# Buffers of one decoder trunk kernel in another order in the on-chip memory, and the last LayerNorm root on another engine

## The chip, the cores and the metric

The kernel runs on one core of one Trainium2 chip. The metric is the device time of one execution in microseconds (us); the median of three runs stands for a kernel. The core has a matrix engine (TensorE, in the profile PE for its matmuls and PEld for the loads of their stationary operand), VectorE (DVE), ScalarE (ACT), GpSimd (POOL), SyncE (SP, which only starts transfers here), and sixteen DMA engines. All of them work beside each other and wait for each other only through semaphores. All buffers of the kernel named below lie in the on-chip memory SBUF: 128 partitions, and in each partition a stretch of bytes. Where in that stretch a buffer lies is the first thing that the change alters. Matmul results go to eight PSUM banks, which the change doesn't touch.

## The reference, cut to what matters

A two-layer trunk on 512 positions of 1024 numbers. Per layer:

```
h = x * (1 + sc1) + sh1                      # sc, sh, gt: from a conditioning vector
y = mixer(h)                                 # projection, two groups of attention heads, output projection w_o
x = layer_norm(ALPHA * x + (1 + gt1) * y)
h = x * (1 + sc2) + sh2
y = (silu(h @ w_gate) * (h @ w_up)) @ w_down
x = layer_norm(ALPHA * x + (1 + gt2) * y)    # layer_norm divides by the root of the variance + 1e-5
```

D_FF, the inner width of the second half, is 2816 = 22 blocks of 128. The four tiles of 128 positions are named t = 0 to 3. The `layer_norm` of layer 1's second half writes the output.

## The kernel before, in words

**Splitting.** Every weight matrix comes from memory in pieces of 128 x 1024 numbers (92 per layer) into a ring of four slots, `w_raw`. ScalarE writes a shortened copy `w_hi` (`convert` and `feed`, lines 1278 and 1432), VectorE the rest, `w_lo = w_raw - w_hi` (lines 1538 and 1957). The data side is split in the same way, into `hT_hi`, `hT_lo` (the transposed h) and `gu_hi`, `gu_lo` (the product of gate and up). Each product then is three matmuls: high by high, high by low, low by high (`split_product`, lines 629 to 631, and `fresh_piece`, lines 691, 692 and 696, for the first tile of a piece).

**The stages of a layer**, in TensorE's order: the input projection (h stationary, weights moving), attention, the output projection (h stationary, weights moving), gate and up of a first group of 12 blocks (`gate_up`: weights stationary, h moving), `down` of that group (`gu_hi` and `gu_lo` stationary, weights moving), and gate, up and down of the other 10 blocks. A piece of `down` is 24 matmuls of 512 moving columns (4 tiles x 2 blocks x 3 products), a piece of gate or up 24 too (8 blocks x 3). TensorE's order is written out by hand; it waits on `hi_ready`, `lo_ready` and the flags of the tiles. SP starts the load of a piece into a slot when VectorE has taken the low half of the piece before it there.

**The places in SBUF.** `sb` takes buffers one behind the other, in the order in which the lines stand (128 to 163 and 167 to 200). Two groups share one region, because they are not alive together: attention's buffers (`pq`, `pk`, `v_b`, `v_a`, `wi`, `qT`, `kiT`, `kT`, `scores`, `pT`; 66,176 bytes per partition) and those of gate, up and down (`gu_hi`, `gu_lo`, `silu_g`, `gu`, `ztmp`; 59,392 bytes). Before, this region is the last. Offsets per partition in bytes, from the first buffer on, added up from the sizes:

| buffer | before | after |
|---|---|---|
| `gu_hi`, `gu_lo` (in the shared region) | 145,792 to 194,944 | 0 to 49,152 |
| `w_hi`, `w_lo` | 16,384 to 49,152 | 66,560 to 99,328 |
| `hT_hi`, `hT_lo` | 65,536 to 98,304 | 99,328 to 132,096 |
| `w_raw` | 0 to 16,384 | 132,096 to 148,480 |
| `xs` (the rows x) | 49,152 to 65,536 | 148,480 to 164,864 |
| the rest, from `scratch` on | 98,304 to 145,792 | 164,864 to 212,352 |

**The end of the kernel.** For each tile VectorE finishes the sum (`residual`, lines 1793, 1796, 1801), takes mean and variance (`moments`, lines 1807 and 1808, which write the variance to `rs_in`), and then `output_tile` (lines 1817 to 1832): two operations on half a row each, `(x - mean) * g` (line 1823), and two more, `x * root + b` (line 1830). The reciprocal root comes from GpSimd (`rsqrt`, line 476, a power of -0.5), which waits for `rs_asked` and raises `rs_done`; line 1830 waits for it. SP then sends each half row out (line 452). ScalarE has nothing to do after its last weight piece.

Of the kernel before, what the change touches and what calls it, by code (L numbers as in the profile page):

```python
# [8 lines left out]
F32R = mybir.dt.float32r  # L9
# [4 lines left out]
P = 128  # L14
D_MODEL, SEQ, DEPTH = 1024, 512, 2
HD = 64
HEADS = 8
# [99 lines left out]
def build_trunk(nc, x, c_col, positions, inv_freq, weights, w_ada, b_ada, b_gate, ln_col, ln_row, sinks, g_col, out):  # L117
    with ExitStack() as ctx:
        def sb(name, shape, dt=F32, on=ctx):
            return on.enter_context(nc.sbuf_tensor(name, shape, dt))  # L120

        def sem(name):
            return ctx.enter_context(nc.semaphore(name))
# [1 line left out]
        bank = [ctx.enter_context(nc.psum_tensor(f"bank{i}", [P, 512], F32)) for i in range(8)]  # L125


        w_raw = sb("w_raw", [P, RING, PW])
        w_hi = sb("w_hi", [P, RING, PW], F32R)
        w_lo = sb("w_lo", [P, RING, PW], F32R)  # L130
        xs = sb("xs", [P, T, D_MODEL])
        hT_hi = sb("hT_hi", [P, KD, SEQ], F32R)
        hT_lo = sb("hT_lo", [P, KD, SEQ], F32R)
        scratch = sb("scratch", [P, PW])
        ada_w = sb("ada_w", [P, RING, PW])
        ada_acc = sb("ada_acc", [P, 2, PW])
# [25 lines left out]
        top8 = sb("top8", [P, T, 8])  # L162
        exp_first = sb("exp_first", [P, 1])


        with ExitStack() as att:
            pq = sb("pq", [P, 2, T, 512], on=att)
            pk = sb("pk", [P, T, 256], on=att)

            v_b = sb("v_b", [P, T, P + HD], on=att)  # L170
            v_a = sb("v_a", [P, T, P + HD], on=att)
            wi = sb("wi", [P, T, HEADS], on=att)
            qT = sb("qT", [P, 2, PAIRS, SEQ], on=att)
            kiT = sb("kiT", [P, SEQ], on=att)


            kT = sb("kT", [P, 2, KV_HEADS, SEQ], on=att)
            scores = sb("scores", [P, SC_W], on=att)
            pT = sb("pT", [P, PT_RING, 512], on=att)

        prob = pq[:, 1]

        y = pk[:].rearrange("p t n -> p (t n)").rearrange("p (b n) -> p b n", b=2)
# [8 lines left out]
        first_ada += [pT[:, 2 * n:2 * n + 2, :].rearrange("p a s -> p (a s)") for n in range(2)]  # L192
        first_ada += [pq[:, 0, 2 * n:2 * n + 2, :].rearrange("p a s -> p (a s)") for n in range(2)]
        first_ada += [pk[:].rearrange("p t n -> p (t n)"), g_row[:]]
        with ExitStack() as ffn:
            gu_hi = sb("gu_hi", [P, FG[0], SEQ], F32R, on=ffn)
            gu_lo = sb("gu_lo", [P, FG[0], SEQ], F32R, on=ffn)
            silu_g = sb("silu_g", [P, 2, SEQ], on=ffn)
            gu = sb("gu", [P, 2, SEQ], on=ffn)
            ztmp = sb("ztmp", [P, HALF], on=ffn)  # L200


        raw_in = [sem(f"raw_in{i}") for i in range(RING)]
# [45 lines left out]
        av_done = sem("av_done")  # L249
        rs_asked = sem("rs_asked")  # L250
        rs_done = sem("rs_done")
        y_ready = sem("y_ready")
        y_transposed = sem("y_transposed")
        yT_hi = sem("yT_hi")
# [102 lines left out]
        def rs_index(l, r):  # L357
            return 16 * l + r
# [100 lines left out]
        def _(pool):  # L459
# [99 lines left out]
            for l in range(DEPTH):  # L559
                if l == 0:  # L560
                    ada_fetch(2 * KD + 4 + RING)
                    pool.wait_ge(tables_ready, 1)
                if l == 0:
                    ada_fetch(3 * KD + 4)
                else:
                    for t in range(T):
                        rope(l, 0, t)
                pool.wait_ge(roped, at_roped(l, 0, T - 1))
                for g in range(KV_HEADS):
                    other = slice((1 - g) * HD, (2 - g) * HD)  # L570
                    nc.gpsimd.memset(kT[other, :, g, :], 0.0).then_inc(keys_zeroed, 1)
                    pool.wait_ge(keys_zeroed, 2 * l + g + 1)
                if l == 0:
                    pool.wait_ge(small_in, 16 * 4)
                if l == 0:
                    ada_fetch(ASIDE_FROM + RING)
                for t in range(T):
                    rope(l, 2, t)
                for t in range(T):
                    rope_keys(l, t)  # L580
                for i in range(64 + LAG_ROOT):
                    if i in ASIDE_AT and l == 0:
                        ada_fetch(ASIDE_FROM + RING + ASIDE_AT.index(i) + 1)
                    if i in ROPE_AT:
                        rope(l, 4, ROPE_AT.index(i))
                    if i == ROPE_AT[-1]:
                        pool.wait_ge(roped, at_roped(l, 4, T - 1))
                        pool.dma_start(scratch[:], b_gate[2 * l].to_broadcast([P, D_MODEL])).then_inc(gate_in[0], 16)
                    if (i - LAG_ROOT) % 8 == 7 and i > LAG_ROOT:
                        rsqrt(l, (i - LAG_ROOT) // 8)  # L590
                    if i in AFFINE_AT and l > 0:
                        affine(2 * l, AFFINE_AT.index(i))
                    if i in GAIN_AT:
                        gain(l, GAIN_AT.index(i))
                    if i in WO_AT:
                        gained_low_half(l, WO_AT.index(i))
                if l == 0:
                    ada_fetch(5 * KD + RING)
                ln_rows(2 * l + 1)
                for t in range(T):  # L600
                    rsqrt(l, 8 + t)
                if l == 0:
                    base = 5 * KD + RING
                    with pool.Fori(0, FG[0] // 2) as i:
                        for j in range(KD):

                            pool.wait_ge(ada_used, i * KD + (base + j - RING + 1))
                            pool.dma_start(ada_w[:, j % RING, :], w_ada[i + (base + j) // KD, (base + j) % KD])\
                                .then_inc(ada_in[j % RING], 16)
                    fetched[0] = base + KD * FG[0] // 2  # L610
                    ada_fetch(6 * DEPTH * KD)
                ln_rows(2 * l + 2)
                for t in range(T):
                    rsqrt(l, 12 + t)


# [648 lines left out]
        def _(act):  # L1265
# [197 lines left out]
            for l in range(DEPTH):  # L1463
                for c in range(2):
                    if c == 1:
                        convert(l, C0P[2] + 2)
                    for t in range(T):
                        if (l, c) != (0, 0):
                            evacuate(l, c, t)
                        if c == 0 and t == 1:  # L1470
                            convert(l, C0P[1] + 2)
                    convert(l, C0P[c + 1] + 3 + c)
                for t in range(T):
                    copy_q(l, 0, t)
                convert(l, C0P[3] + 1)
                copy_keys(l, 1)
                for n in range(6):
                    for h in range(4):
                        relu(l, n // 2, 4 * (n % 2) + h)
                    if n == 0:  # L1480
                        convert(l, C0P[3] + 2)
                    elif n <= T:
                        evacuate(l, 2, n - 1)
                convert(l, C0P[4] + 3)
                for t in range(T):
                    evacuate(l, 3, t)
                for t in range(T):
                    copy_q(l, 2, t)
                convert(l, C0P[4] + 4)
                nc.scalar.activation(exp_first[:], ident[:, 0:1], ACT.Exp)  # L1490
                copy_keys(l, 3)
                attention(l)
                for t in range(T):
                    convert(l, WO_P + 4 + t + 1)
                for t in range(2):
                    build_h(2 * l + 1, t, 0, 0)
                convert(l, GU_P[0] + 3)
                for t in range(2, T):
                    build_h(2 * l + 1, t, 0, GU_P[0] + 4)
                feed(l, 0)  # L1500

                act.wait_ge(h_lo, at_tile(2 * l + 1, T - 1))
                act.wait_ge(h_hi, at_tile(2 * l + 1, T - 1))
                act.dma_start(scratch[:], b_gate[2 * l + 1].to_broadcast([P, D_MODEL])).then_inc(gate_in[1], 16)
                convert(l, GU_P[1] + 4)
                feed(l, 1)
                convert(l, NP)
                if l + 1 < DEPTH:
                    for t in range(2):
                        build_h(2 * l + 2, t, 4, 0)  # L1510
                    convert(l + 1, 3)
                    for t in range(2, T):
                        build_h(2 * l + 2, t, 4, 4)

# [2 lines left out]
        def _(dve):  # L1519
# [297 lines left out]
            def output_tile(t):  # L1817
# [3 lines left out]
                for half in range(2):  # L1821
                    cols = slice(half * HALF, (half + 1) * HALF)
                    m = nc.vector.scalar_tensor_tensor(out=xs[:, t, cols], in0=xs[:, t, cols],
                                                       scalar=mean_var[:, t, 0:1], in1=g_row[:, cols],
                                                       op0=ALU.subtract, op1=ALU.mult)
                step(m)
                dve.wait_ge(rs_done, r + 1)
                for half in range(2):
# [361 lines left out]
```

## Time and profile before

| | us |
|---|---|
| median of 3 runs | 1285.44 (1285.26 to 1285.64) |
| the profiled execution | 1285.4 |
| its span, first to last instruction | 1283.7 |
| TensorE busy | 1240.9 (97% of the span) |
| VectorE busy | 801.4 (62%) |
| ScalarE busy | 508.6 (40%) |
| GpSimd busy | 274.9 (21%) |
| DMA, mean over the span | 123 GB/s |

A row of the timeline or of a group names line, engine, operation, output<-inputs and shapes. A matmul's own length overlaps its successor's (they are pipelined); how fast a run of them goes is read from the starts. Idle time of an engine that nobody waits for costs nothing.

### The profile page before, as it was taken

Reading aid. Unit: us, or ns where it says so; the run is one execution under the profiler, and the core shown is the slowest. Engines: PE = TensorE matmul, PEld = TensorE weight load, DVE = VectorE, ACT = ScalarE, POOL = GpSimd, SP = SyncE. Lnnn points to the kernel's source line nnn. Section 1 sums busy time; section 2 is a strip of 40 time slices with the busy share of each in tenths; the row PEclk is TensorE's granted clock in tenths of the full one; section 3 lists DMA queues with packets and bytes.
Section 4 is the critical chain, followed back from the end, with each engine's and each line's share of the span. In section 5 each row is a group of like instructions: output and inputs, shape, how many; then the busy total and the mean of one; then the engine's idle time right before and its main releaser. Section 6 shows DMA issues by size and latency. Waiting matters only on the chain. (4 is left out here: it accounts for less than half of the span.)

```text
span 1283.7 us, 18344 instructions
## 1 busy us (share of the span) xinstructions
PE 1240.9 (97%) x6394; PEld 1031.5 (80%) x6394; DVE 801.4 (62%) x1399; ACT 508.6 (40%) x1024; POOL 274.9 (21%) x282
## 2 busy tenths in 40 slices
PE   5999989999999999999999999999999999999996
PEld 5778877889888788888888788788988878888885
DVE  6888997776776764333776699756733364433337
ACT  4555568354333112222144566852633321222210
POOL 4027237501111010000007466670000000000001
PEclk9999999999999999999999999999999999999999
DMA  9672011434788554232423210121332234222311
GB/s 357 242 273 81 33 50 54 149 113 157 271 276 273 171 178 149 98 98 98 165 98 99 66 66 1 51 67 66 99 112 90 95 104 140 92 93 95 98 50 66
DMA packets 44850, 158.30 MB, mean 123 GB/s; under 512 B 5872, under 2 KB 5872, under 8 KB 44784
## 3 DMA queue, kind: packets, MB, share of 16 engines
q1 hardware_dynamic: 30528, 109.07, 24.8%
q0 software_dynamic: 12960, 47.19, 10.9%
q10 hardware_dynamic: 1296, 1.17, 0.3%
q8 instruction: 40, 0.66, 0.2%
q14 instruction: 26, 0.21, 0.1%
HBM read 155.31 MB, written 2.10 MB: 123 GB/s over the span
## 5 line engine op out<-in xcount | busy, mean ns | idle before, releaser
L629 PE MATMUL bank<-hT_hi,w_hi 128*128 128x512 f32 x640 | 249.7, 390 | 0.0
L630 PE MATMUL bank<-hT_lo,w_hi 128*128 128x512 f32 x640 | 249.3, 390 | 0.0
L631 PE MATMUL bank<-hT_hi,w_lo 128*128 128x512 f32 x640 | 249.3, 390 | 0.0
L1957 DVE TENSOR_TENSOR w_lo<-w_raw,w_hi 128x1024 fp32r<-128x1024 f32 x88 | 107.8, 1225 | 147.2 <-ACT w_hi L1432 147.2
L1278 ACT ACTIVATE w_hi<-w_raw 128x1024 fp32r<-128x1024 f32 x96 | 100.7, 1062 | 207.9 <-PE bank L631 195.0
L1432 ACT ACTIVATE w_hi<-w_raw 128x1024 fp32r<-128x1024 f32 x88 | 93.0, 1057 | 161.1 <-PE bank L631 155.8
L629 PE MATMUL bank<-w_hi,hT_hi 128*128 128x512 f32 (+2 forms) x392 | 148.1, 378 | 3.0 <-ACT pq L1314 2.0
L1538 DVE TENSOR_TENSOR w_lo<-w_raw,w_hi 128x1024 fp32r<-128x1024 f32 x88 | 114.1, 1311 | 55.6 <-ACT w_hi L1278 54.3
L631 PE MATMUL bank<-w_hi,hT_lo 128*128 128x512 f32 (+2 forms) x392 | 142.6, 364 | 0.0
L630 PE MATMUL bank<-w_lo,hT_hi 128*128 128x512 f32 (+2 forms) x392 | 142.5, 364 | 0.0
L631 PEld LDWEIGHTS bank<-hT_hi,w_lo 128*128 128x128 f32 x640 | 120.2, 188 | 25.2
L629 PEld LDWEIGHTS bank<-hT_hi,w_hi 128*128 128x128 f32 x640 | 120.2, 188 | 24.9
L630 PEld LDWEIGHTS bank<-hT_lo,w_hi 128*128 128x128 f32 x640 | 120.2, 188 | 24.5
L629 PE MATMUL bank<-w_hi,gu_hi 128*128 128x512 f32 x264 | 104.5, 396 | 0.0
L630 PE MATMUL bank<-w_lo,gu_hi 128*128 128x512 f32 x264 | 104.3, 395 | 0.0
L631 PE MATMUL bank<-w_hi,gu_lo 128*128 128x512 f32 x264 | 104.3, 395 | 0.0
L476 POOL TENSOR_TENSOR rs_out<-rs_in,minus_half 128x1 f32<-128x1 f32 x32 | 22.3, 698 | 358.0 <-DVE rs_in L1808 333.6
L1983 DVE TENSOR_TENSOR gu<-bank,silu_g 128x512 f32<-128x512 f32 x44 | 30.4, 692 | 102.3 <-PE bank L631 101.8
L629 PEld LDWEIGHTS bank<-w_hi,hT_hi 128*128 128x128 f32 x392 | 74.0, 189 | 21.6 <-issue 7.0
L1425 ACT ACTIVATE silu_g<-bank 128x512 f32<-128x512 f32 x44 | 26.4, 599 | 156.3 <-PE bank L631 149.8
L631 PEld LDWEIGHTS bank<-w_hi,hT_lo 128*128 128x128 f32 x392 | 73.9, 189 | 11.4
L630 PEld LDWEIGHTS bank<-w_lo,hT_hi 128*128 128x128 f32 x392 | 74.1, 189 | 9.9 <-issue 0.5
(203 smaller groups left out, 2197.4 us busy)
## 6 DMA issues: line engine op xcount, KB each, us to landing
w_raw<-in_weights SPq DMA_DIRECT2D x184, 512.0 KB, 3.5
ada_w<-in_w_ada POOLq DMA_DIRECT2D x80, 512.0 KB, 5.2
ada_w<-in_w_ada SPq DMA_DIRECT2D x4, 512.0 KB, 6.5
qT<-in_w_ada SPq DMA_DIRECT2D x4, 512.0 KB, 10.2
xs<-in_x SPq DMA_DIRECT2D x4, 512.0 KB, 15.6
g_row<-in_ln_row POOLq DMA_DIRECT2D x4, 512.0 KB, 5.2
b_row<-in_ln_row POOLq DMA_DIRECT2D x4, 512.0 KB, 6.3
trunk_out<-xs SPq DMA_DIRECT2D x8, 256.0 KB, 2.1
```

Source lines behind the costliest of these rows:

```text
L476: nc.gpsimd.tensor_tensor(rs_out[:, n:n + 1], rs_in[:, n:n + 1], minus_half[:], ALU.pow)\
L629: pe.matmul(dst, a_hi, b_hi, start=first, stop=False)
L630: pe.matmul(dst, a_hi, b_lo, start=False, stop=False)
L631: return pe.matmul(dst, a_lo, b_hi, start=False, stop=last)
L1278: nc.scalar.activation(w_hi[:, p % RING, :], w_raw[:, p % RING, :], ACT.Copy).then_inc(hi_ready, 1)
L1425: nc.scalar.activation(silu_g[:, f, :], bank[GU_BANK[g] + 2 * f][:], ACT.Silu)\
L1432: nc.scalar.activation(w_hi[:, s, :], w_raw[:, s, :], ACT.Copy).then_inc(hi_ready, 1)
L1538: nc.vector.tensor_tensor(w_lo[:, p % RING, :], w_raw[:, p % RING, :], w_hi[:, p % RING, :].bitcast(F32), ALU.subtract).then_inc(lo_ready, 1)
L1957: nc.vector.tensor_tensor(w_lo[:, s, :], w_raw[:, s, :], w_hi[:, s, :].bitcast(F32), ALU.subtract).then_inc(lo_ready, 1)
L1983: nc.vector.tensor_tensor(gu[:, f, :], bank[GU_BANK[g] + 2 * f + 1][:], silu_g[:, f, :], ALU.mult).then_inc(gu_ready, 1)
```

## The change

Two edits. First, the lines that take the buffers stand in another order: the two groups that share a region come first, a buffer `shared` of 16,640 words holds that region's place, then `w_hi`, `w_lo`, `hT_hi`, `hT_lo`, then `w_raw` and `xs`, then the rest as before. No instruction is added, removed or moved by this. Second, for the last tile of the last layer the reciprocal root isn't taken on GpSimd: ScalarE takes the square root (with a square root of one column of `ident` ahead of it, after its last weight piece), and VectorE takes the reciprocal of that, between its two operations of line 1823.

```
+        with ExitStack() as att:
+            pq = sb("pq", [P, 2, T, 512], on=att)
...
+        with ExitStack() as ffn:
+            gu_hi = sb("gu_hi", [P, FG[0], SEQ], F32R, on=ffn)
+            gu_lo = sb("gu_lo", [P, FG[0], SEQ], F32R, on=ffn)
...
+        sb("shared", [P, 16640])
         w_hi = sb("w_hi", [P, RING, PW], F32R)
         w_lo = sb("w_lo", [P, RING, PW], F32R)
-        xs = sb("xs", [P, T, D_MODEL])
         hT_hi = sb("hT_hi", [P, KD, SEQ], F32R)
         hT_lo = sb("hT_lo", [P, KD, SEQ], F32R)
+        w_raw = sb("w_raw", [P, RING, PW])
+        xs = sb("xs", [P, T, D_MODEL])
...
# GpSimd
-                for t in range(T):
+                for t in range(T if l + 1 < DEPTH else T - 1):
                     rsqrt(l, 12 + t)
...
# ScalarE, behind its last convert
+            n = rs_index(DEPTH - 1, 12 + T - 1)
+            nc.scalar.activation(exp_first[:], ident[:, 0:1], ACT.Sqrt)
+            act.wait_ge(rs_asked, n + 1)
+            nc.scalar.activation(rs_out[:, n:n + 1], rs_in[:, n:n + 1], ACT.Sqrt).then_inc(last_root, 1)
...
# VectorE, output_tile, in the loop over the two halves of line 1823
+                    if t == T - 1 and half == 0:
+                        dve.wait_ge(last_root, 1)
+                        nc.vector.reciprocal(rs_out[:, r:r + 1], rs_out[:, r:r + 1]).then_inc(rs_done, 1)
```

## Rows read from the trace of the kernel before

**Rows 1.** The page's busy times and its 40 slices: TensorE and its granted clock.

```profile
PE 1240.9 (97%) x6394; PEld 1031.5 (80%) x6394; DVE 801.4 (62%) x1399; ACT 508.6 (40%) x1024; POOL 274.9 (21%) x282
...
PE   5999989999999999999999999999999999999996
...
PEclk9999999999999999999999999999999999999999
```

**Rows 2.** Busy TensorE by stretch (start:end, length, busy, matmuls, clock, DMA share, GB/s).

```profile
440.00:490.00 50.00, 50.00 (x216) 1.00 0.52 178
...
1220.00:1270.00 50.00, 50.00 (x217) 1.00 0.16 53
510.00:590.00 80.00, 80.00 (x354) 1.00 0.30 98
```

**Rows 3.** ScalarE's timeline in layer 1's last down stage (start, length, ...).

```profile
1233.42 1.06 ACT L1278 ACTIVATE w_hi<-w_raw 128x1024 fp32r<-128x1024 f32 x1 [4.53 <-PE bank L631]
...
1250.15 1.06 ACT L1278 ACTIVATE w_hi<-w_raw 128x1024 fp32r<-128x1024 f32 x1 [4.51 <-PE bank L631]
```

**Rows 4.** VectorE's timeline in layer 0's first down stage.

```profile
451.60 1.23 DVE L1538 TENSOR_TENSOR w_lo<-w_raw,w_hi 128x1024 fp32r<-128x1024 f32 x1 [3.55 <-ACT w_hi L1278]
457.20 1.23 DVE L1538 TENSOR_TENSOR w_lo<-w_raw,w_hi 128x1024 fp32r<-128x1024 f32 x1 [4.38 <-ACT w_hi L1278]
```

**Rows 5.** ScalarE's timeline in layer 0's second gate and up stage.

```profile
538.80 1.07 ACT L1432 ACTIVATE w_hi<-w_raw 128x1024 fp32r<-128x1024 f32 x1 [3.89 <-PE bank L631]
...
549.68 1.06 ACT L1432 ACTIVATE w_hi<-w_raw 128x1024 fp32r<-128x1024 f32 x1 [3.90 <-PE bank L631]
```

**Rows 6.** TensorE's timeline in layer 0's output projection.

```profile
249.74 0.39 PE L629 MATMUL bank<-w_hi,hT_hi 128*128 128x512 f32 x1
...
251.78 0.39 PE L629 MATMUL bank<-w_hi,hT_hi 128*128 128x512 f32 x1
```

**Rows 7.** The same engine just behind a run of one-column matmuls.

```profile
261.29 0.40 PE L692 MATMUL bank<-w_hi,hT_lo 128*128 128x512 f32 x1
...
263.14 0.39 PE L692 MATMUL bank<-w_hi,hT_lo 128*128 128x512 f32 x1
```

**Rows 8.** Groups by line and shape, the first of each three products (count behind x).

```profile
L629 PE MATMUL bank<-hT_hi,w_hi 128*128 128x512 f32 x640 | 249.7, 390 | 0.0
...
L629 PE MATMUL bank<-w_hi,hT_hi 128*128 128x512 f32 x280 | 114.6, 409 | 3.0 <-ACT pq L1314 2.0 <-DVE hT_lo L1639 0.9
...
L629 PE MATMUL bank<-w_hi,gu_hi 128*128 128x512 f32 x264 | 104.5, 396 | 0.0
...
L691 PE MATMUL bank<-w_hi,gu_hi 128*128 128x512 f32 x88 | 35.7, 405 | 0.0
...
L691 PE MATMUL bank<-w_hi,hT_hi 128*128 128x512 f32 x34 | 13.8, 407 | 0.0
```

**Rows 9.** Groups of other engines that read or write moved buffers.

```profile
L1957 DVE TENSOR_TENSOR w_lo<-w_raw,w_hi 128x1024 fp32r<-128x1024 f32 x88 | 107.8, 1225 | 147.2 <-ACT w_hi L1432 147.2
...
L1865 DVE TENSOR_TENSOR xs<-xs,g_row 128x1024 f32<-128x1024 f32 x8 | 9.8, 1224 | 0.5 <-DVE gu_lo L1988 0.3
```

**Rows 10.** VectorE's timeline for the last tile.

```profile
1274.58 0.21 DVE L1807 BATCH_NORM_AGGREGATE mean_var<-stats 128x2 f32<-128x12 f32 x1
1274.82 0.15 DVE L1808 TENSOR_SCALAR rs_in<-mean_var 128x1 f32<-128x1 f32 x1
1274.89 1.40 DVE L1823 SCALAR_TENSOR_TENSOR xs<-xs,mean_var,g_row 128x512 f32<-128x512 f32 x2
1276.33 1.41 DVE L1830 SCALAR_TENSOR_TENSOR xs<-xs,rs_out,b_row 128x512 f32<-128x512 f32 x2
```

**Rows 11.** GpSimd's timeline for the last tile.

```profile
1275.05 0.99 POOL L476 TENSOR_TENSOR rs_out<-rs_in,minus_half 128x1 f32<-128x1 f32 x1 [4.59 <-DVE rs_in L1808]
```

**Rows 12.** Groups with the nearest shapes to what is added.

```profile
L1761 DVE RECIPROCAL recip<-rowsum 128x8 f32<-128x8 f32 x8 | 1.6, 196 | 0.0
...
L1490 ACT ACT_TABLE_LOAD x2 | 2.6, 1283 | 0.0
...
L1490 ACT ACTIVATE exp_first<-ident 128x1 f32<-128x1 f32 x2 | 0.4, 202 | 0.0
```

More of the change, by code:

```diff
@@ L125, in build_trunk @@
         bank = [ctx.enter_context(nc.psum_tensor(f"bank{i}", [P, 512], F32)) for i in range(8)]
-        w_raw = sb("w_raw", [P, RING, PW])
+        with ExitStack() as att:
+            pq = sb("pq", [P, 2, T, 512], on=att)
+            pk = sb("pk", [P, T, 256], on=att)
+            v_b = sb("v_b", [P, T, P + HD], on=att)
+            v_a = sb("v_a", [P, T, P + HD], on=att)
+            wi = sb("wi", [P, T, HEADS], on=att)
+            qT = sb("qT", [P, 2, PAIRS, SEQ], on=att)
+            kiT = sb("kiT", [P, SEQ], on=att)
+            kT = sb("kT", [P, 2, KV_HEADS, SEQ], on=att)
+            scores = sb("scores", [P, SC_W], on=att)
+            pT = sb("pT", [P, PT_RING, 512], on=att)
+        with ExitStack() as ffn:
+            gu_hi = sb("gu_hi", [P, FG[0], SEQ], F32R, on=ffn)
+            gu_lo = sb("gu_lo", [P, FG[0], SEQ], F32R, on=ffn)
+            silu_g = sb("silu_g", [P, 2, SEQ], on=ffn)
+            gu = sb("gu", [P, 2, SEQ], on=ffn)
+            ztmp = sb("ztmp", [P, HALF], on=ffn)
+        sb("shared", [P, 16640])
         w_hi = sb("w_hi", [P, RING, PW], F32R)
         w_lo = sb("w_lo", [P, RING, PW], F32R)
-        xs = sb("xs", [P, T, D_MODEL])
         hT_hi = sb("hT_hi", [P, KD, SEQ], F32R)
         hT_lo = sb("hT_lo", [P, KD, SEQ], F32R)
+        w_raw = sb("w_raw", [P, RING, PW])
+        xs = sb("xs", [P, T, D_MODEL])
         scratch = sb("scratch", [P, PW])
@@ L163, in build_trunk @@
         exp_first = sb("exp_first", [P, 1])
[L166 to L179, printed above, removed]
         prob = pq[:, 1]
@@ L194, in build_trunk @@
         first_ada += [pk[:].rearrange("p t n -> p (t n)"), g_row[:]]
[L195 to L200, printed above, removed]
         raw_in = [sem(f"raw_in{i}") for i in range(RING)]
@@ L251, in build_trunk @@
         rs_done = sem("rs_done")
+        last_root = sem("last_root")
         y_ready = sem("y_ready")
```

## The prediction

> **What bounds the kernel now.** I read the page first: TensorE is busy 97% of the span and in nearly every slice 9 tenths or more, at the full granted clock, 2.4 GHz; VectorE is the next at 62% [rows 1]. A busy matrix engine can still be waiting inside its matmuls, so the next view is how many matmuls a stretch holds. Within three stretches TensorE is busy for all of 50, 50 and 80 us, so no semaphore holds it there; what counts is the pace [rows 2]. 354 matmuls in 80 us of gate and up are one each 226 ns; 217 in 50 us of down are one each 230 ns, with one or two cut off at the edges. All of them stream 512 columns of the same type.
>
> For the pace without edges I take an engine that follows TensorE piece by piece. In layer 1's last down stage ScalarE converts a piece whenever one comes free, and its first and fourth shown starts are 16.73 us apart: three pieces, 72 matmuls, 232.4 ns each [rows 3]. In layer 0's first down stage, once it runs, VectorE's two low halves are 5.60 us apart, 24 matmuls, 233.3 ns each [rows 4]. In gate and up the same step two pieces on is 10.88 us, 48 matmuls, 226.7 ns each [rows 5]. In the output projection nine gaps take 2.04 us, 226.7 ns [rows 6]. So the slow pace belongs to down alone, and by 5.7 to 6.6 ns a matmul.
>
> What is particular to down? Its moving operands are `w_hi` and `w_lo`, as in the output projection; its shapes and patterns are the same; it writes the same PSUM banks. Only the stationary operand is another buffer: `gu_hi` and `gu_lo` in place of `hT_hi` and `hT_lo`. In the table of offsets two things set them apart. They lie furthest out, from 145,792 bytes on, where h ends at 98,304. And their offset is 384 bytes past a multiple of 512, while all slices of h and of the weights in the 512-column stages begin at multiples of 512. Either may make the load of the next stationary operand get in the way of the moving columns more often. A third row goes with a clash of the two reads: after an interruption, with h, eight gaps take 1.85 us, 231 ns each, before the pace settles at 226.7 [rows 7]. It looks as if the two reads of a matmul fall into a step that fits, and in down never find it.
>
> **The change, part by part.** Part one adds and removes no instruction; its work is only in the pace. Down has 264 + 88 first products, times three, 1056 matmuls [rows 8]. Of them 2 x 288 are in the first group's down and 2 x 240 in the second's (12 and 10 blocks, four tiles, two halves, three products). If their pace becomes that of h: 576 x (233.3 - 226.7) = 3.8 us and 480 x (232.4 - 226.7) = 2.7 us, together 6.5 us. I take the rates of rows 3 and 4 for all stages of their group. Each of the eight down phases and the two resumptions behind the gate's spreading will need a settling of about eight gaps at 231 ns, 0.04 us each [rows 7], 0.4 us. That leaves 6.1 us. It arrives at the end whole, because TensorE doesn't wait in those stages [rows 2], and the others have room: a piece costs ScalarE 1.06 us and VectorE 1.23 us of the 5.6 us that it takes TensorE [rows 3, 4], and gate and up already run at the faster rate with the same ring.
>
> After the change the offset of everything in these products is a multiple of 512, and all of it ends at 132,096. So under "alignment" the gain is sure and nothing else moves; under "distance" it is sure for `gu`, and h and the weights must be asked about: they move out, from 98,304 to 132,096 at most, into a stretch in which no stationary or moving operand of this kind lies before. I take nothing for it, since alignment fits both the table and the unsettled steps, and since the rows show no slope between the weights at 16,384 and h at 98,304. For the bound, see the third rival.
>
> Attention's buffers move by the same 145,792 bytes as `gu`. From below I take nothing for their matmuls; from above, if the 280 + 196 or so value products won 3 ns each, half of what down's do, 1.4 us. I have no such rows, so it goes into the range only. The other engines: VectorE's 1024-column difference takes 1225 ns on the weights and 1224 ns on `xs` and `g_row`, far apart [rows 9]. So no term for them, and SP's queue and the DMAs change only their targets.
>
> Part two, the root. For the last tile the variance is ready at 1274.97. GpSimd starts at 1275.05 and ends at 1276.04 [rows 11]; VectorE's two operations of line 1823 end at 1276.29, and line 1830 begins 0.04 us behind them [rows 10], the same gap as between 1274.79 and 1274.82. So GpSimd's root is covered, and its removal is worth nothing. What is added on the path: a reciprocal of one column between the two halves. It costs between 0.07 us (line 1808's one column, start to next start) [rows 10] and 0.20 us (the 128 x 8 reciprocal's own length) [rows 12]; I take 0.12. It waits for ScalarE: from 1274.97 a one-column operation of 0.20 us [rows 12] is done near 1275.2, half of line 1823 near 1275.6, so the wait is covered. If the table of the square root had to be loaded then, 1.28 us more [rows 12], it would end near 1276.5, and the second half, both operations of line 1830 and the last two output transfers, all queued behind, would come 0.9 us later. But the change loads it behind the last weight piece, whose conversion starts at 1250.15 [rows 3], over 20 us earlier, on an engine without other work. Part two: +0.12, between 0.07 and 1.0.
>
> Sum: 1285.4 (the profiled execution; its span is 1283.7) - 6.1 + 0.1 = 1279.4. The median before, 1285.44, is the same within 0.1, so 1279.4 stands for the median too. A measurement of this kernel tells about 0.2%, 2.6 us, from no change.
>
> **The rivals.** *The place doesn't matter.* Down may be slow for a reason that moves with it, such as the order of its products or who wrote `gu`. For: the page can't show addresses. Against: the same moving buffers, shapes and banks run at 226.7 with h [rows 6]. Time: 1285.4 + 0.1 = 1285.5. The Trainium skill speaks for this one, in "SBUF — State Buffer", "Who interferes with whom": TensorE has two read ports, one for the moving operand and one for the weight load, independent, and it waits on no one; by that rule the placement of the buffers is worth nothing and the sum would be 1285.5. The traces bear it out only so far that no other engine disturbs the steady 226.7.
>
> *Half and half.* Distance counts, and it begins within `hT_lo` (115,712 to 132,096). Then its products, a third of those with h, take the price over: 280 + 34 as stationary and 640 as moving operand [rows 8], 954 x 6.1 ns = 5.8 us. The gain is eaten: 1285.2. With `hT_lo` slow only as stationary, 314 x 6.1 = 1.9 us: 1281.3.
>
> *The other side: h pays instead of gu.* One mechanism: the price belongs to far buffers and begins before 99,328, so that all of h pays it, as stationary operand in 3 x 314 products and as moving operand in 3 x 640 [rows 8]. 2862 x 6.1 ns = 17.5 us against 6.1: 1296.8. It decides once more than 8.6 us, 1,410 matmuls, have taken the price over. For: h does move out by 33,792 bytes. Against: the start would have to lie within the 1,024 bytes between h's old end and its new beginning, or little later, out of a gap of 47,488.
>
> *Part two stalls*: the table is loaded late, 1280.3; it changes no sign and is in the range.
>
> **How the numbers follow.** The forecast, `gu` at h's pace: 0.62, alone 1278 to 1280.5. Half and half 0.14, of which 0.07 ends near 1281 and 0.07 near 1285. The place doesn't matter: 0.13. The other side: 0.11. Faster by over 0.2%: 0.62 + 0.07 = 0.69; within: 0.07 + 0.13 = 0.20; slower: 0.11. The range starts at 1277.5 (no settling cost, and attention's 1.4 us) and reaches over the no-change cases to 1286.0; what it leaves out is mainly the other side.
>
> **What would show it.** Right: ScalarE's conversions in the last down stage 5.44 us apart in place of 5.58, VectorE's in the first the same, more matmuls per 50 us there (220 or 221), 226.7 ns still in gate and up and in the output projection, and no other stage shorter by over 1 us. At the end, a reciprocal between the halves of line 1823 and line 1830 about 0.12 us later behind the variance than before. Wrong: down still at 232 to 233 ns (the first rival), or gate and up above 226.7 (the second or third, told apart by whether one product in three or all are slower).

## The result, and the profile after

| | before | after |
|---|---|---|
| median (range), us | 1285.54 (1285.26 to 1286.56), 4 runs | 1275.86 (1275.31 to 1276.16), 4 runs |
| the profiled execution, us | 1285.4 | 1275.61 |
| its span, us | 1283.7 | 1273.8 |

The ratio of the times is 0.9923, 95% interval 0.9906 to 0.994: 9.7 us less, where the forecast was 6.0 less, and 1.6 us below the lower end of the range. The span fell by 9.9 us. Two places hold all of it.

**First, down's pace.** Three windows of TensorE after (as in [rows 2]; the last one begins 5 us sooner, because the kernel ends sooner):

```profile
440.00:490.00 50.00, 50.00 (x222) 1.00 0.52 179
510.00:590.00 80.00, 80.00 (x354) 1.00 0.29 93
1215.00:1265.00 50.00, 50.00 (x222) 1.00 0.14 53
```

Down now has 222 matmuls in 50 us, where it had 216 and 217; gate and up still have 354 in 80. ScalarE's timeline after, in the last down stage and behind it (line numbers in rows are those of the kernel that ran, so they differ a little from kernel to kernel):

```profile
1233.36 1.06 ACT L1280 ACTIVATE w_hi<-w_raw 128x1024 fp32r<-128x1024 f32 x1 [4.38 <-PE bank L633]
...
1244.24 1.06 ACT L1280 ACTIVATE w_hi<-w_raw 128x1024 fp32r<-128x1024 f32 x1 [4.38 <-PE bank L633]
1245.32 1.28 ACT L1517 ACT_TABLE_LOAD   x1
...
1268.59 0.20 ACT L1519 ACTIVATE rs_out<-rs_in 128x1 f32<-128x1 f32 x1 [21.77 <-DVE rs_in L1814]
```

Two pieces take 10.88 us, 48 matmuls, 226.7 ns each; before it was 232.4 [rows 3]. VectorE's low halves in the first down stage say the same, 5.44 us for 24 matmuls, 226.7 ns against 233.3 [rows 4]:

```profile
450.89 1.23 DVE L1544 TENSOR_TENSOR w_lo<-w_raw,w_hi 128x1024 fp32r<-128x1024 f32 x1 [3.29 <-ACT w_hi L1280]
456.33 1.23 DVE L1544 TENSOR_TENSOR w_lo<-w_raw,w_hi 128x1024 fp32r<-128x1024 f32 x1 [4.21 <-ACT w_hi L1280]
```

Gate and up and the output projection kept their pace. After, two pieces of gate and up (ScalarE) take 10.88 us, and nine gaps of the output projection (TensorE) 2.04 us, 226.7 ns a matmul in both, as before [rows 5, 6]:

```profile
536.78 1.06 ACT L1434 ACTIVATE w_hi<-w_raw 128x1024 fp32r<-128x1024 f32 x1 [3.89 <-PE bank L633]
...
547.66 1.06 ACT L1434 ACTIVATE w_hi<-w_raw 128x1024 fp32r<-128x1024 f32 x1 [3.89 <-PE bank L633]
```

```profile
250.27 0.39 PE L631 MATMUL bank<-w_hi,hT_hi 128*128 128x512 f32 x1
...
252.31 0.39 PE L631 MATMUL bank<-w_hi,hT_hi 128*128 128x512 f32 x1
```

The last tile's variance, written by VectorE at 1274.82 before [rows 10], is now written at 1268.40 (VectorE's timeline after):

```profile
1268.40 0.15 DVE L1814 TENSOR_SCALAR rs_in<-mean_var 128x1 f32<-128x1 f32 x1
...
1269.13 0.16 DVE L1835 RECIPROCAL rs_out<-rs_out 128x1 f32<-128x1 f32 x1
1269.20 0.73 DVE L1829 SCALAR_TENSOR_TENSOR xs<-xs,mean_var,g_row 128x512 f32<-128x512 f32 x1
1269.97 1.42 DVE L1840 SCALAR_TENSOR_TENSOR xs<-xs,rs_out,b_row 128x512 f32<-128x512 f32 x2
```

So TensorE's stages gave 6.42 us. The other 3.5 us of the span must lie **behind the variance**: from there to the end it was 8.9 us (1283.7 - 1274.82), and is 5.4 (1273.8 - 1268.40). But VectorE's part did not get shorter: from the variance to line 1840 it is 1.57 us, before to line 1830 1.51.

**Second, the end of the program.** The profile puts the closing instructions of each engine's queue on line 118 (a queue is named with a q behind the engine). Their rows before (name, count, duration in ns, first and last start):

```profile
L118 ACTq DRAIN  x1: 1072/1072/1072, 1250.2 to 1250.2; - x1
...
L118 POOLq DRAIN  x1: 8468/8468/8468, 1275.0 to 1275.0; - x1
L118 DVEq DRAIN  x1: 1451/1451/1451, 1276.3 to 1276.3; - x1
L118 SPq COMPARE_BRANCH  x1: 38/38/38, 1279.8 to 1279.8; - x1
...
L118 SPq EVENT_SEMAPHORE  x1: 17/17/17, 1283.7 to 1283.7; - x1
```

The drain is such a closing instruction; in these rows it starts when the queue's last piece of work starts. On ScalarE and VectorE it is as long as that work, 1.07 us beside a conversion of 1.06 [rows 3], 1.45 beside two operations of 1.41 together [rows 10]. On GpSimd it is 8.47 us, though the last root takes only 0.99 [rows 11]. It began with that root at 1275.0 and ended at 1283.5, and GpSimd's two closing semaphore instructions follow it at 1283.5 and 1283.6. SP was past its last transfer at 1279.8 and then waited 3.7 us; the program ended at 1283.7. After:

```profile
L118 POOLq DRAIN  x1: 8468/8468/8468, 1263.2 to 1263.2; - x1
...
L118 SPq COMPARE_BRANCH  x1: 38/38/38, 1273.5 to 1273.5; - x1
...
L118 SPq EVENT_SEMAPHORE  x1: 17/17/17, 1273.8 to 1273.8; - x1
```

GpSimd's last work is now the third tile's root, so the same drain starts at 1263.2 and ends at 1271.6, two microseconds before SP is through. The waits of SP near the end (waiter, what it waited for, us in total, times, longest), before:

```profile
SPq L118 <- PEq L118: 3.7, 1, 3.7
```

and after:

```profile
SPq L118 <- PEq L118: 0.2, 1, 0.2
```

The row names PE's queue, but that one's own drain began at 1268.0 and took 4.37 us, so it was long over; the engine that was late is GpSimd, by its drain. That reading is tested below by a spare operation. The 3.5 us less in that wait are the part that the forecast missed.

### The profile page after: what moved, and what is told of

It reads as the page before. It is cut to its first block and busy times, and to the rows that moved or that the text cites. A ratio compares the mean times of both kernels' runs of the same rounds, so it can differ in the third digit from the quotient of the medians.

```text
span 1273.8 us, 18347 instructions
## 1 busy us (share of the span) xinstructions
PE 1235.1 (97%) x6394; PEld 1031.4 (81%) x6394; DVE 801.3 (63%) x1400; ACT 510.3 (40%) x1027; POOL 273.8 (21%) x281
```

## The experiments

The changes of the two parts alone, and two tests of the readings, were run together; so were the four runs behind them, and the last two.

**The new places alone.** The buffers in the new order; all four roots on GpSimd, as before. Against the kernel after:

```
-                for t in range(T if l + 1 < DEPTH else T - 1):
+                for t in range(T):
                     rsqrt(l, 12 + t)
...
-            nc.scalar.activation(rs_out[:, n:n + 1], rs_in[:, n:n + 1], ACT.Sqrt).then_inc(last_root, 1)
...
-                        nc.vector.reciprocal(rs_out[:, r:r + 1], rs_out[:, r:r + 1]).then_inc(rs_done, 1)
```

> The new order of the buffers alone, with the last root on GpSimd as before. Theory (place in the down stages, GpSimd's closing drain at the end): down at 226.7 ns a matmul and about 6.3 us less than before, near 1279.2; the drain of 8.47 us starts with the last root again, so some 3.5 us lie between the last output transfer's end and the program's end. Rival (the whole 9.7 us come from the place, the root is worth nothing): near 1275.8, and the end no longer than in the changed kernel.

Measured: 1279.67 us (5 runs), 0.9954 (0.994 to 0.9967). Its closing rows:

```profile
L118 POOLq DRAIN  x1: 8465/8465/8465, 1268.8 to 1268.8; - x1
L118 SPq COMPARE_BRANCH  x1: 38/38/38, 1273.6 to 1273.6; - x1
```

SP is through at 1273.6, as early as in the full change, and the drain ends at 1268.8 + 8.47 = 1277.3; the span is 1277.5. Part one is worth the forecast's 6 us (5.8 by the medians).

**The new root alone.** The old places; the root of the last tile on ScalarE. Against the kernel before:

```
-                for t in range(T):
+                for t in range(T if l + 1 < DEPTH else T - 1):
                     rsqrt(l, 12 + t)
...
+            nc.scalar.activation(rs_out[:, n:n + 1], rs_in[:, n:n + 1], ACT.Sqrt).then_inc(last_root, 1)
...
+                        nc.vector.reciprocal(rs_out[:, r:r + 1], rs_out[:, r:r + 1]).then_inc(rs_done, 1)
```

> The old order of the buffers, with the last root on ScalarE. Theory: down stays at 232 to 233 ns, and the program ends 3.4 us sooner, near 1282.1, because GpSimd's drain starts at the third tile's root, 5.6 us earlier, and is over before the last transfer. Rival (the root is worth nothing, or costs the reciprocal's 0.1 us): 1285.5.

Measured: 1282.14 us (10 runs), 0.9975 (0.9965 to 0.9984), with down at its old pace: three pieces of the last down stage take 16.73 us, as in [rows 3].

```profile
L118 POOLq DRAIN  x1: 8470/8470/8470, 1269.6 to 1269.6; - x1
L118 SPq COMPARE_BRANCH  x1: 38/38/38, 1280.1 to 1280.1; - x1
```

The drain ends at 1278.1, before SP; the span is 1280.4. So the move of the root is worth 3.3 us, where the forecast had a loss of 0.1. 5.8 and 3.3 make 9.1 of the 9.7; the run with the new places alone spread over 1.5 us (1278.75 to 1280.29), more than what is missing.

**A spare operation on GpSimd.** The kernel after, with one more root of the last tile on GpSimd, which nobody reads or waits for.

```
+            n = rs_index(DEPTH - 1, 12 + T - 1)
+            pool.wait_ge(rs_asked, n + 1)
+            nc.gpsimd.tensor_tensor(top8[:, 0, 0:1], rs_in[:, n:n + 1], minus_half[:], ALU.pow)
```

> The changed kernel plus one operation on GpSimd: when the last tile's variance is there it takes the root too, into a column that nobody reads; nothing waits for it. Theory (the drain behind GpSimd's last operation ends the program): the drain starts at about 1268.5 and ends at about 1277.0, so the span is near 1277.2 and the time near 1279.0. Rival (what counts is who waits for the root): no change, 1275.9.

Measured: 1279.3 us (4 runs), 0.995 (0.9935 to 0.9966).

```profile
L118 POOLq DRAIN  x1: 8450/8450/8450, 1269.0 to 1269.0; - x1
L118 SPq COMPARE_BRANCH  x1: 38/38/38, 1273.9 to 1273.9; - x1
```

An operation of 0.99 us on an idle engine, off every path inside the kernel, costs 3.4 us against the kernel after: its drain ends at 1269.0 + 8.45 = 1277.5, and the span is 1277.7. This settles the second part: not what ScalarE and VectorE do with the root, but when GpSimd does its last work.

**Alignment or distance: 128 bytes ahead of the shared region.** The kernel before, with 128 unused bytes ahead of that region: `gu` then begins at a multiple of 512, and is further out still.

```
+        sb("pad", [P, 32])
         with ExitStack() as att:
```

> The kernel before with one edit: a buffer of 128 bytes that nobody uses ahead of the shared region, so that gu begins at 145,920 bytes, a multiple of 512, still the furthest out. Alignment: down at 226.7 ns a matmul, 1285.4 - 6.3 = 1279.1. Distance: down stays at 232 to 233 ns, 1285.4.

Measured: 1279.69 us (4 runs), 0.9956 (0.9941 to 0.9972). ScalarE in the last down stage:

```profile
1228.36 1.06 ACT L1279 ACTIVATE w_hi<-w_raw 128x1024 fp32r<-128x1024 f32 x1 [4.38 <-PE bank L632]
...
1244.68 1.06 ACT L1279 ACTIVATE w_hi<-w_raw 128x1024 fp32r<-128x1024 f32 x1 [4.38 <-PE bank L632]
```

Three pieces in 16.32 us, 226.7 ns a matmul. One line does what the whole new order does, with `gu` as far out as ever. Distance falls.

**The other way round: gu near, and 384 bytes off.** The kernel after, with 32 words less in `shared`: weights and h lie 384 bytes past a multiple of 512, `gu` stays first.

```
-        sb("shared", [P, 16640])
+        sb("shared", [P, 16608])
```

> The changed kernel with the shared place 16,608 words long in place of 16,640: gu stays the nearest buffer, at 0, and the weights and h begin 384 bytes past a multiple of 512 from it, level with each other. Alignment (the difference of the two operands' offsets counts): down at 232 to 233 ns again, gate and up and the projections at 226.7, about 6.3 us lost: 1282.2. Distance: 226.7 everywhere, 1275.9.

Measured: 1281.6 us (7 runs), 0.9969 (0.9958 to 0.9981). ScalarE in the second gate and up stage, and in the last down stage:

```profile
538.39 1.07 ACT L1434 ACTIVATE w_hi<-w_raw 128x1024 fp32r<-128x1024 f32 x1 [3.89 <-PE bank L633]
...
549.27 1.06 ACT L1434 ACTIVATE w_hi<-w_raw 128x1024 fp32r<-128x1024 f32 x1 [3.89 <-PE bank L633]
...
1233.10 1.06 ACT L1280 ACTIVATE w_hi<-w_raw 128x1024 fp32r<-128x1024 f32 x1 [4.53 <-PE bank L633]
...
1249.83 1.06 ACT L1280 ACTIVATE w_hi<-w_raw 128x1024 fp32r<-128x1024 f32 x1 [4.51 <-PE bank L633]
```

Down is back at 16.73 us for three pieces, 232.4 ns, to the digit that of [rows 3]. Gate and up stay at 226.7 (10.88 us for 48), though both of their operands are now 384 bytes off. So it isn't the offset of a buffer that counts, but how the two operands of a matmul lie to each other.

**Everything shifted by 384 bytes.** The kernel after, with unused bytes ahead of all buffers.

```
+        sb("front", [P, 96])
         with ExitStack() as att:
```

> The changed kernel with 384 unused bytes ahead of everything: every operand's own address changes by 384 bytes, no difference between two changes. If the difference counts: 226.7 everywhere, 1275.9. If each address must itself sit right: all stages of 512 columns slower, by up to 6 ns a matmul, some 4,000 matmuls, 1275.9 + 24 = 1300.

Measured: 1275.56 us (one run), within the range of the kernel after: the common offset costs nothing, which leaves the difference alone.

**Differences of 64 and 256.** Two runs of the kernel after, each with other sizes of `shared` and an unused `pad` ahead of h.

```
-        sb("shared", [P, 16640])
+        sb("shared", [P, 16656])
...
+        sb("pad", [P, 64])
         hT_hi = sb("hT_hi", [P, KD, SEQ], F32R)
```

This puts the weights 64 bytes past `gu`'s grid, and h 256 past that of the weights.

> The changed kernel with the weights 64 bytes off gu's multiple of 512 and h a further 256 bytes off the weights. If any difference from a multiple of 512 costs: down, gate and up and the projections all near 232, some 24 us, 1300. If the period is 256 bytes: gate and up and the projections stay at 226.7. If 64 bytes are fine: down stays at 226.7.

Measured: 1279.57 us (one run). ScalarE in the last down stage:

```profile
1231.62 1.06 ACT L1281 ACTIVATE w_hi<-w_raw 128x1024 fp32r<-128x1024 f32 x1 [4.43 <-PE bank L634]
...
1248.10 1.06 ACT L1281 ACTIVATE w_hi<-w_raw 128x1024 fp32r<-128x1024 f32 x1 [4.43 <-PE bank L634]
```

16.48 us for 72: 228.9 ns in down. Gate and up, at a difference of 256, keep 226.7. Down's loss is 1056 x 2.2 = 2.3 us. The other 1.4 us were lost before any of the stages in question: TensorE stood idle for 2.84 us ahead of its work at 32.33 (1.08 us in the kernel after), and then ran for a stretch at a granted clock of 0.50, its lower level of 1.2 GHz, where it had 1.00 after (TensorE's window in this run):

```profile
33.60:36.50 2.90, 2.90 (x8) 0.50 1.04 411
```

The matmul that starts at 48.38 after starts at 49.85 here. Whether the places have a part in that, a single run doesn't show.

The other run has 16,576 words in `shared` and a `pad` of 16: the weights 256 bytes off `gu`, h 64 off the weights.

> The two differences exchanged: weights 256 bytes off gu's multiple of 512, h 64 bytes off the weights. If the period is 512: all near 232. If it is 256: down at 226.7, gate and up and the projections slower. If 64 bytes are fine there too: all at 226.7, 1275.9. A difference at which the pace falls below 226.7 would be new to both theories.

Measured: 1282.3 us (one run). ScalarE in gate and up and in the last down stage, then TensorE in layer 0's output projection:

```profile
539.34 1.06 ACT L1435 ACTIVATE w_hi<-w_raw 128x1024 fp32r<-128x1024 f32 x1 [3.95 <-PE bank L634]
...
561.31 1.06 ACT L1435 ACTIVATE w_hi<-w_raw 128x1024 fp32r<-128x1024 f32 x1 [3.95 <-PE bank L634]
...
1229.23 1.06 ACT L1281 ACTIVATE w_hi<-w_raw 128x1024 fp32r<-128x1024 f32 x1 [4.38 <-PE bank L634]
...
1250.99 1.06 ACT L1281 ACTIVATE w_hi<-w_raw 128x1024 fp32r<-128x1024 f32 x1 [4.38 <-PE bank L634]
```

```profile
249.17 0.40 PE L633 MATMUL bank<-w_lo,hT_hi 128*128 128x512 f32 x1
...
251.97 0.40 PE L633 MATMUL bank<-w_lo,hT_hi 128*128 128x512 f32 x1
```

Down, at a difference of 256: 21.76 us for 96 matmuls, 226.7 ns, so together with gate and up of the run before, 256 bytes are as good as none. Gate and up: 21.97 us for 96, 228.9 ns. The output projection: twelve gaps in 2.80 us, 233.3 ns. Both of these have h 64 bytes past the weights; but in gate and up h moves, and in the output projection the weights do. So the sign seems to count, and the next run asked for that.

**192 bytes.** `shared` 16,688 words, `pad` 48: each 192 past the one before it, which is 64 short of a multiple of 256.

> The changed kernel with the weight halves 192 bytes past a multiple of 256 from gu, and h 192 bytes past one from the weight halves. 'Signed difference' (the pace depends on the moving operand's offset less the stationary one's, taken modulo 256: 0 gives 226.7, 64 gave 229.0 in down of the 64-byte run and 229.0 in gate and up of the next one, 128 gives 232.8, 192, which is 64 the other way, gave 233.4 in the output projection): down and gate/up at about 233.4 ns, the output projection (192 less, so 64) at about 229; down + 1056 x 6.6 ns = 7.0 us, gate and up + 1920 x 6.6 = 12.7, the output projection about + 2: near 1297. 'Size of the distance alone' (64 either way is the same, and the output projection paid more for a reason of its own): down and gate/up 229.0, the output projection 233.4, + 2.4 + 4.2 + 5: near 1287.

Measured: 1293.95 us (one run). ScalarE in gate and up and in the last down stage, TensorE in the output projection:

```profile
531.45 1.06 ACT L1435 ACTIVATE w_hi<-w_raw 128x1024 fp32r<-128x1024 f32 x1 [4.05 <-PE bank L634]
...
553.85 1.06 ACT L1435 ACTIVATE w_hi<-w_raw 128x1024 fp32r<-128x1024 f32 x1 [4.05 <-PE bank L634]
...
1239.61 1.06 ACT L1281 ACTIVATE w_hi<-w_raw 128x1024 fp32r<-128x1024 f32 x1 [4.54 <-PE bank L634]
...
1262.01 1.06 ACT L1281 ACTIVATE w_hi<-w_raw 128x1024 fp32r<-128x1024 f32 x1 [4.54 <-PE bank L634]
```

```profile
249.43 0.39 PE L632 MATMUL bank<-w_hi,hT_hi 128*128 128x512 f32 x1
...
251.49 0.39 PE L632 MATMUL bank<-w_hi,hT_hi 128*128 128x512 f32 x1
```

22.40 us for 96 in both, 233.3 ns; nine gaps in 2.06 us, 229 ns, in the output projection: the two numbers have changed places, as "signed difference" said. The time is 3 us short of what it expected, and part of that is in products that it left out, those of 256 columns. TensorE's group of one of the three, after and here (busy, mean ns of one):

```profile
L1086 PE MATMUL bank<-hT_lo,w_hi 128*128 128x256 f32 x128 | 18.0, 283 | 0.0
```

```profile
L1087 PE MATMUL bank<-hT_lo,w_hi 128*128 128x256 f32 x128 | 17.4, 278 | 0.0
```

All three together went from 54.4 to 52.8 us of busy time, but 0.6 of these 1.6 us came back as waiting: the idle time ahead of the first of the three, until ScalarE has h, went from 0.5 to 1.1. The rest is open.

**32 bytes.** `shared` 16,648 words, `pad` 8.

> The changed kernel with the weight halves 32 bytes past a multiple of 256 from gu, and h 32 bytes past one from the weight halves. 'Signed difference', the price growing with the bytes: down and gate/up between 226.7 and 229.0, about 227.8; the output projection (32 bytes the other way) between 226.7 and 233.4, about 230; near 1275.9 + 1.2 + 2.1 + 3 = 1282. If a short distance is free or even helps, as 64 bytes did for the products of 256 columns (from 121.2 to 118.7 ns in gate and up): 226.7 or less in the first two, near 1276 or below, and then it would be a version that is as fast as the changed kernel or faster.

Measured: 1299.16 us (one run), slower than before. ScalarE in gate and up:

```profile
534.68 1.06 ACT L1435 ACTIVATE w_hi<-w_raw 128x1024 fp32r<-128x1024 f32 x1 [4.06 <-PE bank L634]
...
557.08 1.06 ACT L1435 ACTIVATE w_hi<-w_raw 128x1024 fp32r<-128x1024 f32 x1 [4.06 <-PE bank L634]
```

TensorE in its output projection:

```profile
248.51 0.40 PE L633 MATMUL bank<-w_lo,hT_hi 128*128 128x512 f32 x1
...
250.15 0.39 PE L634 MATMUL bank<-w_hi,hT_lo 128*128 128x512 f32 x1
```

A miss: 32 bytes cost the full price, 233.3 ns, in gate and up (and in down, by the same gap of 22.40 us); the output projection, 32 bytes the other way, has seven gaps in 1.64 us, 234 ns. The price doesn't grow with the bytes. No run beat the kernel after by more than the spread of its own runs.

What the runs give for a 512-column matmul, by the place of the moving operand less that of the stationary one, modulo 256 bytes:

| difference | ns | from |
|---|---|---|
| 0 | 226.7 | after; gate and up and the output projection before; at 256 bytes, gate and up of the first 64-byte run and down of the second |
| 32 | 233.3 | gate and up of the 32-byte run |
| 64 | 228.9 to 229 | down and gate and up of the 64-byte runs, the output projection at 192 |
| 128 | 232.4 to 233.3 | down before [rows 3, 4]; down 384 bytes off |
| 192 | 233.3 | the output projection of the second 64-byte run; gate and up and down at 192 |
| 224 | 234 | the output projection of the 32-byte run (seven gaps) |

One thing these runs can't separate: the load of a stationary operand starts together with the matmul ahead of its own (in the trace before, the load at 450.48 us with the matmul at 450.48, for the one at 450.71), and all stationary slices of a stage lie at multiples of 256 bytes from one another. So the difference may be that to the stationary operand of the same matmul or of the next.

## Why the prediction was right, and where it failed

**What bounds the kernel**: right. TensorE's pace inside its matmuls was the thing to read, and down was the stage that paid.

**Part one, 6.1 us**: right in size (6.42 to the variance, 5.8 by the medians of either run that has the faster down alone) and in place: gate and up and the output projection kept their pace, and all of the gain arrived at the end. It chose "alignment", and the runs with 128 and 384 bytes show that; but it described it wrongly. "384 bytes past a multiple of 512" is no property of `gu` that costs anything. The difference between the operands counts, and a multiple of 256 is enough. The 0.4 us that the sum took off for settling were not followed. The 1.4 us that the range allowed for attention's value products didn't come: their two groups are busy 40.4 and 31.0 us before and after.

**Part two: "GpSimd's root is covered, and its removal is worth nothing."** This is the step that failed. The root was covered for everyone inside the kernel, but the program also waits for GpSimd's queue to drain, and that began with the root and took 8.47 us. The term should have been a gain: SP was done at 1279.8, the program at 1283.7, and its wait in between was 3.7 us, so about that much was there, less the new work on the path; the new root alone measured 3.3. The rows of line 118 were in the trace before; the argument followed VectorE to the last operation of line 1830, and never asked what fills the 6.0 us between its end (1276.33 + 1.41) and the span's end.

**The added reciprocal, 0.12**: it took 0.07 from start to next start, at the lower bound. The table load at 1245.32 was hidden, and ScalarE's root was there at 1268.79, before VectorE asked at 1269.13.

**The rivals.** "The place doesn't matter" falls by the new places alone. The rule given with it, from the Trainium skill's "SBUF — State Buffer", "Who interferes with whom", is that TensorE's two read ports are independent. If that left the places without effect, as the rival took it, the measurement differs, and it decides: the same instructions take 226.7 or 233.3 ns by 32 bytes of difference between the two operands. "Half and half" and "h pays" fall with the output projection and gate and up at 226.7 in the kernel after, with h 33,792 bytes further out. "Part two stalls" did not come to pass. None of them had the end of the program in it, and so the range's lower end had no room for it.

## What to carry to other kernels

Read the engines' closing rows before costing anything near the end: an engine's last instruction can set the end of the program long after its result was used; on GpSimd here the end came no sooner than 8.5 us behind the start of that instruction. Where matmuls stream without a wait but at two paces, compare the addresses of their two operands; here a multiple of 256 bytes between them saved up to 6.6 ns of 233, and one unused buffer of 128 bytes brought 5.8 us of the whole. The stages must agree with each other: a pad that suits one pair of buffers moves every other pair.

## What the runs showed of the hardware that was not expected

GpSimd's closing drain takes 8.45 to 8.47 us in all the kernels above, beside a last root of 0.99 us; why it is so long was not tried, nor whether another kind of last operation shortens it.

The pace of 512-column matmuls has a price that depends on the signed difference of the operands' places, and not smoothly: 32 bytes cost 6.6 ns, 64 bytes 2.2, 128 between 5.7 and 6.6, and 64 short of a multiple of 256 cost 6.6. At the granted 2.4 GHz, 226.7 ns are 544 cycles and 233.3 ns 560. With 256 columns it went the other way, if little: 128 products of one kind were busy 17.4 us at a difference of 192 and 18.0 at 0. What makes this step, in the reads of the two operands or elsewhere, was not shown; the runs only show that it follows their difference.
